# Second layer: weight low halves and key-page products moved from GpSimd to VectorE

### What is the reference?

```python
# second layer (i = 1)
h = rmsnorm(x, norm_mix[1])
z = h @ w_in_sb                    # q, k, v, mq: the panels "q", "k", "v"
z_keys = einsum('bqhd,bkhd->bhqk', q, keys) * scale + bias   # sample: keys = 4096 cached ones
...                                # stick-breaking weights, sum over values, memory attention
x = x + concat([tok, m_out]) @ w_out              # panels "o"
up = rmsnorm(x, norm_ffn[1]) @ w_ffn_up           # panels "u"
y = (silu(conv(gate)) * val) @ w_ffn_down         # panels "d"
```

### Which lines change?

on_vector becomes true for every quarter of q, o, u and d. GpSimd keeps the low parts of k, v and the first layer, and the page loads. All 8 key chunks are multiplied on VectorE into the tile prod, and GpSimd's function for them and its semaphore go.

```diff
-PRODUCTS_AFTER = {4: (1, 2, 3), 7: (5,)}
-POOL_CHUNKS = [c for cs in PRODUCTS_AFTER.values() for c in cs]
...
     stage = L1_PANELS[g - L0][0]
-    return stage in "oud" and n % 3 != 0 or stage == "q" and n % 2 == 1
+    return stage in "qoud"
...
                 keys = chunk[c % 4].rearrange("p (t n) -> p t n", t=CT)
-                if c in POOL_CHUNKS:
-
-                    products = keys
-                    dve.wait_ge(kq_ok, POOL_CHUNKS.index(c) + 1)
-                else:
-                    products = prod[:, :, :]
-                    dve.wait_ge(c_in[c % 4], 16 * (c // 4 + 1))
-                    link(tt(products, keys, qb.rearrange("p (a n) -> p a n", a=1).to_broadcast((P, CT, 512)), ALU.mult))
+                products = prod[:, :, :]
+                dve.wait_ge(c_in[c % 4], 16 * (c // 4 + 1))
+                link(tt(products, keys, qb.rearrange("p (a n) -> p a n", a=1).to_broadcast((P, CT, 512)), ALU.mult))
...
-            def key_products(c):
-
-                B7.read(pool, "qb1")
-                pool.wait_ge(c_in[c % 4], 16 * (c // 4 + 1))
-                keys = chunk[c % 4].rearrange("p (t n) -> p t n", t=CT)
-                gp.tensor_tensor(keys, keys, qb.rearrange("p (a n) -> p a n", a=1).to_broadcast((P, CT, 512)), ALU.mult).then_inc(kq_ok, 1)
...
                     page_chunk(n - L1Q["v", 0, 0] + 1)
-                    for c in PRODUCTS_AFTER.get(n - L1Q["v", 0, 0] + 1, ()):
-                        key_products(c)
```

More of the change, by code:

```diff
@@ L361, in build @@
         zl_ok, zc_ok, w_ok, kown_ok, k_st, kt_st, v1_ok, z_ok, t0_ok, t_ok, w1_ok = (sem(n) for n in ("zl_ok zc_ok w_ok kown_ok k_st kt_st v1_ok z_ok t0_ok t_ok w1_ok").split())
-        kq_ok, mxo_ok, pno_ok, mixo_ok, mixl_ok, f_hi, f_lo, gc1_ok = (sem(n) for n in ("kq_ok mxo_ok pno_ok mixo_ok mixl_ok f_hi f_lo gc1_ok").split())
+        mxo_ok, pno_ok, mixo_ok, mixl_ok, f_hi, f_lo, gc1_ok = (sem(n) for n in ("mxo_ok pno_ok mixo_ok mixl_ok f_hi f_lo gc1_ok").split())
         gs_ok, gh_ok, gl_ok, y_ok, c1_st, ksm_ok = (sem(n) for n in ("gs_ok gh_ok gl_ok y_ok c1_st ksm_ok").split())
```

### What does the profiler show before the change?

How to read it: one execution, slowest core, us unless ns; L and a number is a source line. 1 busy time by engine, 2 the same in 40 slices (tenths; PEclk the granted TensorE clock), 3 DMA queues, 4 the chain that set the end, 5 groups by cost and what they waited for, 6 DMA issues and landing times.

```text
span 1006.3 us, 15027 instructions; the slowest of 8 cores (989.2 to 1006.3 us)
## 1 busy us (share of the span) xinstructions
PE 923.7 (92%) x6197; PEld 795.8 (79%) x6197; DVE 472.4 (47%) x688; ACT 439.2 (44%) x813; POOL 450.9 (45%) x350
## 2 busy tenths in 40 slices
PE   3988999998998999999999999999995997787877
PEld 3768768886798999999999999999974674444554
DVE  4583051316524422211122211225889684599998
ACT  4754253437434333422343423435352332487665
POOL 3856233323132433444445444444579342355455
PEclk9999999979787788999999999999996897899899
DMA  8875212111022132333333223323684289998770
GB/s 258 231 197 179 85 42 84 54 42 43 1 84 84 43 84 85 85 84 108 99 88 85 84 85 99 89 65 96 202 240 135 91 258 303 305 307 278 240 232 11
DMA packets 85806, 132.45 MB, mean 132 GB/s; under 512 B 4467, under 2 KB 53757, under 8 KB 83414
## 3 DMA queue, kind: packets, MB, share of 16 engines
q1 hardware_dynamic: 83210, 114.66, 38.5%
q0 software_dynamic: 2528, 16.84, 5.4%
HBM read 126.56 MB, written 4.95 MB: 131 GB/s over the span
## 4 chain that ended last, share of the span: by engine, by line
PE 72%; DVE 17%; ACT 4%; POOL 3%; issue 2%; DMA 2%; SPq 0%; DVEq 0%; ACTq 0%; POOLq 0%
PE PS L537 51%; PE PS L574 6%; DVE parts L1707 4%; PE PS L930 3%; DVE E_r L1707 3%; PE PS L561 3%; POOL parts L2381 2%; DMA chunk<-cache_sb_v,rowsI 2%; PE PS L494 2%; DVE scr L2123 2%; DVE scr L1716 1%; PE PS L740 1%; ACT parts L1184 1%; PE PS L856 1%; DVE xT L2107 1%
## 5 line engine op out<-in xcount | busy, mean ns | idle before, releaser
L2381 POOL TENSOR_TENSOR parts<-wring,parts 128x512 fp32r<-128x512 f32 (+1 forms) x255 | 342.7, 1349 | 448.1 <-ACT parts L1184 447.2
L537 PE MATMUL PS<-hh_r,parts 128*128 128x258 f32 x2048 | 390.7, 292 | 2.2 <-ACT E L1184 1.2
L1184 ACT ACTIVATE parts<-wring 128x512 fp32r<-128x512 f32 (+2 forms) x292 | 178.4, 621 | 394.0 <-PE PS L537 313.0
L537 PEld LDWEIGHTS PS<-hh_r,parts 128*128 128x128 f32 x2048 | 334.1, 199 | 5.0 <-ACT E L1184 1.7
L537 PE MATMUL PS<-hl_r,parts 128*128 128x258 f32 x1024 | 277.9, 291 | 0.0
L537 PEld LDWEIGHTS PS<-hl_r,parts 128*128 128x128 f32 x1024 | 204.6, 200 | 0.3 <-issue 0.3
L537 PE MATMUL PS<-E_r,parts 128*128 128x258 f32 x1056 | 129.2, 283 | 0.0
L537 PEld LDWEIGHTS PS<-E_r,parts 128*128 128x128 f32 x1056 | 127.8, 189 | 0.1
L2010 DVE TENSOR_TENSOR xT<-xT,PS 128x516 f32<-128x516 f32 x32 | 22.2, 692 | 120.0 <-PE PS L537 120.0
L574 PE MATMUL PS<-parts,hh_r 128*128 128x512 f32 (+1 forms) x160 | 53.3, 408 | 14.7 <-DVE scr L2117 12.6
L2054 DVE SCALAR_TENSOR_TENSOR scr<-scr,cv 128x512 f32<-128x512 f32 x22 | 16.6, 756 | 106.2 <-ACT scr L1471 106.2
(11 more groups left out here) (376 smaller groups left out, 1263.3 us busy)
## 6 DMA issues: line engine op xcount, KB each, us to landing
wring<-w_ffn_up SPq DMA_DIRECT2D x30, 1024.0 KB, 6.6
wring<-w_ffn_down SPq DMA_DIRECT2D x12, 1024.0 KB, 6.4
wring<-w_mem_kv SPq DMA_DIRECT2D x8, 1024.0 KB, 12.3
wring<-w_in_gla SPq DMA_DIRECT2D x8, 1024.0 KB, 7.7
wring<-w_out SPq DMA_DIRECT2D x8, 1024.0 KB, 6.8
wring<-w_in_sb SPq DMA_DIRECT2D x8, 1024.0 KB, 6.6
E<-w_ffn_up SPq DMA_DIRECT2D x4, 1024.0 KB, 19.6
chunk<-w_ffn_up SPq DMA_DIRECT2D x4, 1024.0 KB, 14.6
```

The source lines that it names most:

```text
L537: last = mm(PS[:, banks[c], 0:w], part(n, a, 512)[:, P * k:P * k + P], x[:, kk, o:o + w], start=(q == 0 and k == 0 and a == 0 and x is src ...
L1184: return fn(dst, src, ACT.Copy)
L2381: gp.tensor_tensor(part_as(n, 1, src, w), src, part_as(n, 0, src, w), ALU.subtract).then_inc(wlo_ok, 1)
```

### What were the times without the change?

| what | value |
|---|---|
| median of 3 runs | 1008.01 us (1006.73 to 1008.4) |
| profiled execution, its own time | 1008.3 us |
| its span on the slowest core (core 3) | 1006.3 us |
| spans of the 8 cores | 989.2 to 1006.3 us |
| PE busy, whole span | 923.7 us (92%) |
| DVE busy, whole span | 472.4 us (47%) |
| POOL busy, whole span | 450.9 us (45%) |
| ACT busy, whole span | 439.2 us (44%) |
| PE / DVE / POOL busy in 700 to 1006 us | 255.8 / 247.2 / 156.1 of 306.0 us |

### What was expected?

The prediction took VectorE to set the pace at the key pages and in the o, u and d stages. Gains of 10 + 10 less 1 to 2 us for new waits took 19 off 1008: 989 us, range 980 to 1000.

### Did it help?

The edit saved 3.0% of the run time.

The change makes the kernel faster: 978.92 us median of 10 runs against 1007.3 us of the kernel before, timed beside it. The ratio is 0.9701 with a 95% interval of 0.9652 to 0.9751, so about 28 us less, and not the 19 us that were forecast. The ratio leaves out the runs in which the cores of one die ran slower at a lower granted clock. The profiled execution of the kernel after took 980.26 us, its slowest core (core 4) 978.5 us.

A forecast was written before the change was run, and what follows sets the result against it.

The forecast's parts named there:

- The key pages: 9 to 11 us earlier: Second layer's key pages: without GpSimd's products VectorE passes four held-up additions sooner; last key chunk done 9 to 11 us earlier.
- What a moved low part gives, 0.35 us: o, u and d stages: each of some 50 moved low parts saves VectorE 0.35 us, 17 us in all.
- Not all of it becomes span ... I count 9 to 10 us: o, u and d stages: of VectorE's 17 us, 9 to 10 shorten the time, TensorE and DMA engines standing close behind.
- 1 to 2 us for new waits of an engine that does everything in order: Deduction from the summed gains: VectorE, now doing everything in order, causes new waits of 1 to 2 us.
- The moved q quarters: q stage: low parts moved to VectorE were to come out about even.
- The way to the other side, 1012 us by DMA and late low parts: Value pages and u: DMA bounds, low parts reach TensorE too late; near 1012 us; chance of slower 0.04.
- 10 + 10 less 1 to 2: Whole second layer: key pages' gain plus gain of o, u and d, less new waits; 19 us off 1008.
- the second term: o, u and d stages: gain from low parts moved to VectorE, counted as 9 to 10 us, entered as 10.

### Why was the prediction right in its direction and too small?

The main cause of the measured gain is the hold-up: while GpSimd runs a tensor operation that reads SBUF, VectorE's instructions whose inputs all lie in SBUF stand still, reductions excepted. Taking it away gave 11.0 us at the key pages and 18.7 us in the u and d stages.

At the key pages it is one instruction. An addition of 128x264 to the scores, with one tensor input, took 14.01 us where others like it take 0.35, as long as it took until three products of 128x2048 on GpSimd, 4.50 us each, were through; TensorE waited 12.61 us behind it. With the same products on GpSimd started only after the scores were read, no addition took more than 1.03 us on any core and the last key sum came 7.9 us earlier.

In the u and d stages it is many short ones. 47 subtractions of 128x512 that nobody needed, put back on GpSimd in the u and d stages, made these stages 28.9 and 12.9 us longer, 0.90 and 0.86 us for each; as many fills of 1.38 us, which only write, cost 2.8 and 0.7 us. VectorE sets the pace there, so taking GpSimd's subtractions away gave the time back.

Point by point:

- **The key pages: 9 to 11 us earlier, right.** With the key products alone on VectorE, all after the first q product took 10.2 us less; in the whole change the last key sum comes 11.0 us earlier after the first q product (64.1 us after it and not 75.1). The reason given, four additions held up and TensorE held up behind them, is the right one: with GpSimd's products only started later, the four took 1.61 us and not 15.49. That 14.01 of the 15.49 us are one addition, the prediction did not see.
- **What a moved low part gives, 0.35 us (1.0 us for a hold-up, less 0.69 or less for the work): right, with both terms about a tenth of a microsecond too high.** In the u stage of one core 28 of VectorE's instructions were drawn out by 25.6 us in all, 0.91 us each. Back to back a low part takes 0.57 us of VectorE in the mean. VectorE's busy time there fell by 11.2 us though it ran 26 instructions more, 25 of them low parts, and its idle time fell from 4.1 to 2.4 us; together that is the gain of the u stage. The 47 low parts moved in u and d gave 18.7 us, 0.40 us each.
- **"Not all of it becomes span ... I count 9 to 10 us": this step failed.** The forecast had 17 us of VectorE's time in these stages and cut it nearly to half, as TensorE was busy 16.51 of 20 us and the DMA engines 0.98. All of it became span: u gave 13.0 and d 5.7 us, 18.7 together. Uncut, the sum would have been 25 to 26 us. Neither unit that stood close behind was in the way. TensorE's matmuls in the u stage waited 12.4 us for VectorE's low parts, and 2.7 us after the change: it was held back by VectorE, and its busy time rose from 16.51 to 18.41 of 20 us in the same window. The DMA engines were busy because they ran ahead. Their loads start when VectorE and GpSimd have done with a slot of the ring, and in the kernel before every panel of u and d whose landing the traces show was in SBUF at least 9 us before ScalarE began on it, on every core. The share of 0.98 was that of 20 us; over the whole u stage it was 0.88 at 274 GB/s, and over the d stage 0.22 at 74 GB/s. In the kernel after it is 0.99 at 306 GB/s over the u stage, and the panels still land at least 5 us ahead, so even there no engine waits for a load.
- **1 to 2 us for new waits of an engine that does everything in order: not shown.** The value pages and the o stage together took 1.4 us more, but they vary by 3 to 5 us from core to core. Five low parts moved in the o stage too, and no gain shows there. The moved q quarters came out about even, as forecast: with the low parts alone moved, the q stretch was 1.1 us shorter and the key pages behind it 0.7 us longer.
- **The way to the other side, 1012 us by DMA and late low parts, did not happen.** The low parts were not later for TensorE: its waits for them shrank.

So the sum was 10 + 10 less 1 to 2, and the measured one is 11.0 + 18.7 less 1.4, 28.3 us, where the cores' own totals give 28.1. The range of 980 to 1000 us missed 978.92 us because of the second term.

On the mechanism, the Trainium skill, "SBUF — State Buffer", section "Who interferes with whom", says that VectorE's second port pair is GpSimd's only one, locked for a whole instruction, and that a VectorE instruction with two SBUF inputs contends with a GpSimd instruction that reads SBUF but not with one that only writes. The runs agree for two inputs: 28.9 us against 2.8 us in the u stage, and none of the two-input instructions beside a fill drawn out. The addition of 14.01 us and the 128x8 TENSOR_SCALAR that fills held up have one tensor input each, so two inputs are not a condition of every hold-up. The same section has `tensor_reduce` never contending, and here 16 of 16 reductions of 128x2048 beside a GpSimd operation kept their 2.29 us.

### What carries over to other kernels?

Where VectorE sets the pace, do not count a GpSimd operation that reads SBUF as free help: here it took 0.9 us from VectorE for 0.6 us of work that it saved. Price it by the drawn-out instructions of VectorE beside it, and try GpSimd instructions only beside VectorE's work from PSUM, beside reductions, or where VectorE idles. Look above all for a short VectorE instruction that someone waits for, just ahead of a row of long GpSimd operations: here one of 0.35 us waited for three of them. Before discounting a gain because another unit looks nearly full, look whether anybody waits for it. For loads, set their landing against their first use: here the DMA engines were 0.99 busy and still 5 us ahead.

### What did the runs show of the hardware?

Which of VectorE's instructions are held up is sharp. Counted over the eight cores of the kernel before, from the first q product of the second layer on, are those that began while a GpSimd tensor operation ran that had at least 0.1 us to go. Of 424 TENSOR_TENSOR with all inputs in SBUF, 397 were drawn out by more than 0.1 us, by 0.93 us in the mean, and so were all 31 TENSOR_SCALAR from SBUF, by 0.80 us. Of 52 instructions with an input in PSUM and 16 reductions, none was. Beside GpSimd's fills none of 784 TENSOR_TENSOR from SBUF was drawn out, but all 40 TENSOR_SCALAR were, by 0.44 us in the mean.

A held instruction need not get its turn between two GpSimd operations: the addition of 14.01 us stood through three of them in a row, on every core. Why it got no turn between them is not shown.

Cores that run the same program were granted different clocks in the first layer. Windows of the kernel after, from 200 to 300 and 300 to 400 us, core 4:

```profile
200.00:300.00 100.00, 96.34 (x547) 82.26 (x547) 40.86 (x79) 46.12 (x102) 25.41 (x20) 0.80 0.16 43
300.00:400.00 100.00, 96.25 (x695) 95.15 (x695) 34.24 (x57) 39.45 (x65) 36.74 (x29) 0.79 0.24 74
```

and core 0:

```profile
200.00:300.00 100.00, 95.97 (x599) 83.36 (x599) 42.84 (x81) 47.44 (x104) 28.14 (x22) 0.90 0.13 43
300.00:400.00 100.00, 96.06 (x767) 95.00 (x766) 34.86 (x61) 43.56 (x73) 43.27 (x32) 0.97 0.26 85
```

Core 4 made 1242 matmuls in these 200 us and core 0 1366, both at 96% busy; core 4 came to the second layer's q products at 745.8 us and core 0 at 729.6. On core 4 the granted clock stands at 0.81 from 290 to 300 us, between the two levels of 0.5 and 1.00 (1.2 and 2.4 GHz); on core 0 it is 1.00 there. The Trainium skill, "TensorE: Matmul & The Clock Gate", section "Seeing it yourself", names such a third state of 13/16 and says it takes the whole die. The value agrees; the extent does not here: of core 4's die, cores 4 and 5 were granted 0.81 from 290 to 300 us and cores 6 and 7 1.00. Six of the eight cores of the profiled execution before came to q at about 745 us, and two of the eight after, which moves the time of a single execution by 15 us and has nothing to do with the change.
